# A two-layer encoder trunk with a top-2-of-8 mixture of experts: the first weight slot in halves, no end marker, the norm row in two parts, and TensorE's experts written out one by one

## The edit

The gain row of the first norm is loaded as one row of 4 KB, ahead of x, and spread over 128 partitions by two matmuls of `ones` into PSUM; before, a broadcast DMA wrote all 128 partitions. The first weight slot is loaded in two halves, and `high` and `low` are made of each half; the first tile's product begins with the first half of the slot (k 0 to 3) and the first half of its turned rows, and the second tile is turned in between. The gain row of the feed-forward norm is loaded in two parts, columns 0 to 767 as soon as groups C and A have used the row before it, the rest after group B, and `piece(1, 0)` comes before `piece_low(0, 1)`. The ranks of the router take two matmuls and two additions on VectorE in place of five matmuls. TensorE's seven loop items are written out one by one, with constants for addresses and waits, and it reads the count of extra items after the first item; the other engines keep their loops. The end marker's DMA and its wait are gone. (Left out of the diff: the lists of semaphore names.)

```diff
@@ -38,7 +38,7 @@
 V_HEADS = 8
 PROJ = COL_BU + 256
 QK_SLOTS = 5
-HN_FIRST = (2, 4)
+HN_FIRST = (4, 4)
 HN_BASE = (0, HN_FIRST[0] + 6)
 PIECES = 4
 TURNS = 9
@@ -199,7 +199,6 @@
         halves = cols(40)
         warmth = cols(6)
         own_row = cols(2)
-        end_mark = cols(2)
         slot_info = cols(3)
         slot_sum = cols(1)
         next_gate = cols(1)
@@ -309,7 +308,7 @@
             return low[:, r, :] if r < RAW else more_low[:, r - RAW, :]
 
         sems("high_ready", "slot_split", "slot_used", "tile0_done")
         sems("const_made", "const_chain", "dist_made", "masked", "ident_r_made", "router_high", "router_split", "qkg_scaled")
         sems("x_squared", "x_ms", "x_rs", "hn_ready", "turned", "turned_high", "turned_ready", "x_updated")
         sems("piece_ready", "piece_turned", "piece_high", "piece_split")
@@ -318,8 +317,8 @@
         sems("qk_turned", "qkT_a", "qkT_d", "scored", "score_in", "max_chain", "nm_ready", "p_ready", "esink_ready")
         sems("p_turned", "PT_a", "PT_d", "pv_done", "den_chain", "o_ready", "group_squared", "group_rs")
         sems("ff_silu", "ff_acted", "ff_turned", "ff_high", "ff_ready", "ff_done")
              "m_gathered", "m_res", "m_rows_psum", "m_rows_copied", "m_item_psum", "m_item_high", "m_item_ready")
         sems("m_silu", "m_acted", "m_turned", "m_part_high", "m_part_ready", "m_scattered", "m_delivered")
         sems("x_stored")
@@ -338,11 +337,13 @@
                     sp.wait_ge(s["slot_used"], last_there(j) + 1)
                 sp.dma_start(raw_at(j), src).then_inc(landed[raw_place(j)], LANDING)
 
+            sp.dma_start(gain[0:1, :], g_mix[0:1, :]).then_inc(s["first_gain_loaded"], LANDING)
             sp.dma_start(xr[:, 0, :], x[0:P, :]).then_inc(s["x0_loaded"], LANDING)
-            sp.dma_start(gain[:, :], g_mix[0].partition_broadcast(P)).then_inc(s["first_gain_loaded"], LANDING)
+            sp.dma_start(raw[:, raw_place(0), 0:SLOT // 2], w_in[0, 0][:, 0:SLOT // 2]).then_inc(s["first_half"], LANDING)
+            sp.dma_start(raw[:, raw_place(0), SLOT // 2:], w_in[0, 0][:, SLOT // 2:]).then_inc(landed[raw_place(0)], LANDING)
             sp.dma_start(xr[:, 1, :], x[P:2 * P, :]).then_inc(s["x1_loaded"], LANDING)
             for l in range(LAYERS):
-                for c in range(IN_SLOTS):
+                for c in range(1 if l == 0 else 0, IN_SLOTS):
                     send(BASE_IN[l] + c, w_in[l, c])
                 for c in range(OUT_SLOTS):
                     send(BASE_OUT[l] + c, w_out[l, c])
@@ -413,16 +414,17 @@
                     send_item(v + (EXPERTS - 1), expert_of(v), expert_of(v + 1))
             send_item(extra + (EXPERTS - 1), expert_of(extra), None)
 
-            sp.wait_ge(s["m_delivered"], extra + (EXPERTS - 1) + 2)
-            sp.dma_start(end_mark[0:1, 1:2], end_mark[0:1, 0:1]).then_inc(s["end_marked"], LANDING)
-            sp.wait_ge(s["end_marked"], LANDING)
-
 
         @block.gpsimd
         def _(pool):
             def load_gain(n):
-                row = (g_mix, g_out, g_ffn)[n % 3][n // 3]
+                row = (g_mix, g_out)[n % 3][n // 3]
                 pool.dma_start(gain[:, :], row.partition_broadcast(P)).then_inc(s["gain_loaded"], LANDING)
+
+            def load_ffn_gain(l, cut, ready, signal):
+
+                pool.wait_ge(s["hn_ready"], HN_BASE[l] + HN_FIRST[l] + ready)
+                pool.dma_start(gain[:, cut], g_ffn[l][cut].partition_broadcast(P)).then_inc(signal, LANDING)
 
             def load_params(l):
                 for to, src in ((relb[:, :, :], rel[l]), (wsT[:, :, :], w_s[l]), (bs, b_s[l]), (qkg, qk_gain[l]),
@@ -466,7 +468,6 @@
                            allow_small_or_imprecise_dtypes=True).then_inc(s["table_made"], 1)
             pool.wait_ge(s["table_made"], 5)
             pool.sem_inc(s["m_delivered"], 1)
-            nc.gpsimd.memset(end_mark[:, :], 0.0)
             pool.dma_start(wr[:, :], w_router).then_inc(s["router_loaded"], LANDING)
             chain = [0]
 
@@ -556,8 +557,9 @@
                 scale_b(l)
                 group_scale(l, GROUP_A)
                 normalise_b(l)
+                load_ffn_gain(l, slice(0, 768), 4, s["gain_loaded"])
                 group_scale(l, GROUP_B)
-                next_gain(3 * l + 2)
+                load_ffn_gain(l, slice(768, D), 6, s["gain2_loaded"])
                 if l + 1 < LAYERS:
 
                     pool.wait_ge(s["slot_used"], BASE_OUT[l] + 2)
@@ -656,6 +658,10 @@
             def high_to(m):
 
                 for j in range(at[0], m + 1):
+                    if j == 0:
+                        nc.scalar.activation(high[:, split_place(0), SLOT // 2:], raw_at(0)[:, SLOT // 2:], ACT.Copy)\
+                            .then_inc(s["high_ready"], 1)
+                        continue
                     act.wait_ge(landed[raw_place(j)], LANDING * landings(j))
                     if j >= SPLIT:
                         act.wait_ge(s["slot_used"], j - SPLIT + 1)
@@ -688,9 +694,6 @@
                 nc.scalar.activation(warmth[:, warmed[0]:warmed[0] + 1], halves[:, 0:1], function)
                 warmed[0] += 1
 
-            square_rows(0, lambda t: act.wait_ge(s[f"x{t}_loaded"], LANDING))
-            act.wait_ge(s["const_made"], 7)
-            nc.scalar.activation(ident_r[:, :], ident[:, :], ACT.Copy).then_inc(s["ident_r_made"], 1)
 
             def group_high(g, t, to, src, n):
 
@@ -701,9 +704,18 @@
             for l in range(LAYERS):
                 base, after = BASE_IN[l], BASE_OUT[l]
                 if l == 0:
-                    for t in range(TILES):
-                        turn_high(t, [(q, 2 * t + q) for q in range(2)])
-                        high_to(base + t)
+                    act.wait_ge(s["first_half"], LANDING)
+                    nc.scalar.activation(high[:, split_place(0), 0:SLOT // 2], raw_at(0)[:, 0:SLOT // 2], ACT.Copy)\
+                        .then_inc(s["first_high"], 1)
+                    turn_high(0, ((0, 0), (1, 1)))
+                    act.wait_ge(landed[raw_place(0)], LANDING)
+                    high_to(0)
+                    square_rows(0, lambda t: act.wait_ge(s["x0_loaded"], LANDING), (0,))
+                    turn_high(1, ((0, 2), (1, 3)))
+                    act.wait_ge(s["const_made"], 7)
+                    nc.scalar.activation(ident_r[:, :], ident[:, :], ACT.Copy).then_inc(s["ident_r_made"], 1)
+                    high_to(1)
+                    square_rows(0, lambda t: act.wait_ge(s["x1_loaded"], LANDING), (1,))
                     high_to(base + LEAD - 1)
                 else:
                     for q in range(2):
@@ -985,17 +997,23 @@
 
                 for j in range(at[0], m + 1):
                     dve.wait_ge(s["high_ready"], j + 1)
+                    if j == 0:
+                        nc.vector.tensor_tensor(low_at(0)[:, SLOT // 2:], raw_at(0)[:, SLOT // 2:],
+                                                high[:, split_place(0), SLOT // 2:].bitcast(F32), ALU.subtract)\
+                            .then_inc(s["slot_split"], 1)
+                        continue
                     nc.vector.tensor_tensor(low_at(j), raw_at(j),
                                             high[:, split_place(j), :].bitcast(F32), ALU.subtract)\
                         .then_inc(s["slot_split"], 1)
                 at[0] = max(at[0], m + 1)
 
-            def weighed_rows():
-
-                dve.wait_ge(s["first_gain_loaded"], LANDING)
-                for t in range(TILES):
-                    dve.wait_ge(s[f"x{t}_loaded"], LANDING)
-                    nc.vector.tensor_tensor(hn[:, t, :], xr[:, t, :], gain[:, :], ALU.mult).then_inc(s["hn_ready"], 1)
+            def weighed_rows(t):
+
+                dve.wait_ge(s["gain_spread"], 1)
+                dve.wait_ge(s[f"x{t}_loaded"], LANDING)
+                for q in range(2):
+                    cut = slice(512 * q, 512 * q + 512)
+                    nc.vector.tensor_tensor(hn[:, t, cut], xr[:, t, cut], ps[:, 6 + q, :], ALU.mult).then_inc(s["hn_ready"], 1)
 
             def turn_low(u, parts):
                 t = u % TILES
@@ -1027,10 +1045,15 @@
             for l in range(LAYERS):
                 base, after = BASE_IN[l], BASE_OUT[l]
                 if l == 0:
-                    weighed_rows()
-                    for t in range(TILES):
-                        turn_low(t, [(q, 2 * t + q) for q in range(2)])
-                        low_to(base + t)
+                    weighed_rows(0)
+                    dve.wait_ge(s["first_high"], 1)
+                    nc.vector.tensor_tensor(low_at(0)[:, 0:SLOT // 2], raw_at(0)[:, 0:SLOT // 2],
+                                            high[:, split_place(0), 0:SLOT // 2].bitcast(F32), ALU.subtract)\
+                        .then_inc(s["first_low"], 1)
+                    turn_low(0, ((0, 0), (1, 1)))
+                    weighed_rows(1)
+                    low_to(0)
+                    turn_low(1, ((0, 2), (1, 3)))
```

(58 more changed lines are left out.)

## What the kernel has to compute

```python
def reference(x, ...):
    for l in range(DEPTH):                                # DEPTH = 2
        h = rms_norm(x, g_mix[l])
        proj = jnp.matmul(h, w_in[l])                     # 1024 -> 2304
        aq, ak, av, bu, bv, cq, ck, cv = jnp.split(proj, IN_SPLITS, axis=-1)
        o_a = mixer_a(...)      # sliding-window attention with sinks
        o_b = mixer_b(...)      # gMLP gate over 128-position blocks
        o_c = mixer_c(...)      # chunk attention with a relative bias
        go = g_out[l]
        mix = jnp.concatenate([rms_norm(o_a, ...), rms_norm(o_b, ...), rms_norm(o_c, ...)], axis=-1)
        x = x + jnp.matmul(mix, w_out[l])
        h = rms_norm(x, g_ffn[l])
        if l % 2 == 0:
            x = x + swiglu(h, w_gate_d[i], w_up_d[i], w_down_d[i])    # 1024 -> 2816 -> 1024
        else:
            x = x + moe(h, w_router[i], w_gate_e[i], w_up_e[i], w_down_e[i])
    return x

def moe(h, w_router, wg, wu, wd):                         # 8 experts, 1024 -> 3584 -> 1024
    top_v, top_i = lax.top_k(jnp.matmul(t, w_router), TOP_K)          # TOP_K = 2
    combine = sum(one_hot(top_i) * softmax(top_v))
    y = sum over e of combine[:, e:e + 1] * swiglu(t, wg[e], wu[e], wd[e])
```

## Where the time went without the edit

| | |
|---|---|
| time, median of 3 runs (lowest to highest) | 1431.94 us (1430.32 to 1432.55) |
| the profiled execution: its own time, its span in the trace | 1430.32 us, 1428.4 us |
| TensorE (PE) busy | 1387.5 us, 97% of the span |
| VectorE (DVE), ScalarE (ACT), GpSimd (POOL) busy | 78%, 64%, 12% of the span |
| share of PE in the chain that ended last | 93% |
| mean granted TensorE clock | 0.991 of full speed |
| one loop item of the experts, on TensorE (560.61 to 682.15) | 121.54 us, all of it busy, DMA share 0.96 |

### Profiler output for the unedited kernel

The page is one execution under the profiler, slowest core; times in us unless marked ns, Lnnn a source line. Parts: engine busy times, 40 slices in busy tenths (PEclk is TensorE's granted clock), DMA queues, the critical chain, the costliest instruction groups (busy, mean ns, idle before and its releaser), DMA issues.

```text
span 1428.4 us, 19646 instructions
## 1 busy us (share of the span) xinstructions
PE 1387.5 (97%) x7290; PEld 1172.7 (82%) x7290; DVE 1110.6 (78%) x924; ACT 919.6 (64%) x755; POOL 177.2 (12%) x195
## 2 busy tenths in 40 slices
PE   6999999999989999999999999999999999998996
PEld 6998999989967888888888888888888888887885
DVE  5776444467678988988898898888889889887882
ACT  4555333445548776777777777777777777776772
POOL 4422000006037700000000000000000000000000
PEclk9999999999998999999999999999999999999998
DMA  9427555554238999999999899999999999999892
GB/s 377 167 87 258 182 178 177 177 176 163 91 132 335 362 362 352 402 362 372 362 388 374 346 396 361 354 387 370 382 340 398 361 347 404 363 371 359 339 365 62
DMA packets 61976, 433.59 MB, mean 304 GB/s; under 512 B 7123, under 2 KB 7123, under 8 KB 11107
## 3 DMA queue, kind: packets, MB, share of 16 engines
q1 hardware_dynamic: 57314, 415.79, 76.4%
q0 software_dynamic: 4608, 17.09, 3.9%
HBM read 425.51 MB, written 7.34 MB: 303 GB/s over the span
## 4 chain that ended last, share of the span: by engine, by line
PE 93%; DVE 3%; ACT 1%; DMA 1%; issue 1%; POOL 0%; SPq 0%; ACTq 0%; POOLq 0%; DVEq 0%
PE ps L1472 29%; PE ps L1474 29%; PE ps L1473 29%; PE ps L1838 2%; DVE low L988 1%; PE ps L1587 1%; PE ps L1809 1%; PE ps L1568 0%; DMA raw<-in_w_gate_e 0%; DVE relb L1081 0%; PE ps L1585 0%; DMA gain<-in_g_mix 0%; PE ps L1710 0%; PE ps L1557 0%; PE ps L1527 0%
## 5 line engine op out<-in xcount | busy, mean ns | idle before, releaser
L1389 DVE TENSOR_TENSOR low<-raw,high 128x2048 fp32r<-128x2048 f32 x309 | 703.0, 2290 | 119.8 <-ACT high L930 118.1
L930 ACT ACTIVATE high<-raw 128x2048 fp32r<-128x2048 f32 x310 | 595.1, 1920 | 203.3 <-PE ps L1474 122.3
L1472 PE MATMUL ps<-high,item_h 128*128 128x512 f32 x904 | 361.6, 400 | 5.1 <-issue 5.1
L1474 PE MATMUL ps<-high,item_l 128*128 128x512 f32 x904 | 357.3, 395 | 0.0
L1473 PE MATMUL ps<-low,item_h 128*128 128x512 f32 x840 | 332.0, 395 | 0.0
L1472 PEld LDWEIGHTS ps<-high,item_h 128*128 128x128 f32 x904 | 170.7, 189 | 43.3 <-issue 5.7
L1472 PE MATMUL ps<-high,part_h 128*128 128x512 f32 x520 | 206.0, 396 | 0.0
L1474 PE MATMUL ps<-high,part_l 128*128 128x512 f32 x520 | 205.4, 395 | 0.0
L1473 PE MATMUL ps<-low,part_h 128*128 128x512 f32 x520 | 205.2, 395 | 0.0
L1474 PEld LDWEIGHTS ps<-high,item_l 128*128 128x128 f32 x904 | 170.4, 189 | 40.1
L1473 PEld LDWEIGHTS ps<-low,item_h 128*128 128x128 f32 x840 | 158.5, 189 | 35.5
(11 more groups left out here) (243 smaller groups left out, 1401.2 us busy)
## 6 DMA issues: line engine op xcount, KB each, us to landing
raw<-in_w_down_e SPq DMA_DIRECT2D x112, 1024.0 KB, 5.3
raw<-in_w_gate_e SPq DMA_DIRECT2D x104, 1024.0 KB, 5.1
raw<-in_w_up_e SPq DMA_DIRECT2D x104, 1024.0 KB, 5.2
raw<-in_w_in SPq DMA_DIRECT2D x18, 1024.0 KB, 7.3
raw<-in_w_gate_d SPq DMA_DIRECT2D x11, 1024.0 KB, 4.9
raw<-in_w_up_d SPq DMA_DIRECT2D x11, 1024.0 KB, 5.0
raw<-in_w_down_d SPq DMA_DIRECT2D x11, 1024.0 KB, 5.0
raw<-in_w_out SPq DMA_DIRECT2D x8, 1024.0 KB, 5.0
```

The source lines that it names most:

```text
L930: nc.scalar.activation(high[:, split_place(j), :], raw_at(j), ACT.Copy)\
L1389: nc.vector.tensor_tensor(low_at(j), raw_at(j), high[:, split_place(j), :].bitcast(F32), ALU.subtract)\
L1472: nc.tensor.matmul(out_, xh, wh, start=start, stop=False)
L1474: return nc.tensor.matmul(out_, xl, wh, start=False, stop=stop)
```

## Forecast, written ahead of the run

TensorE, busy for 97% of the span, was taken to bound the kernel, so its idle time counts; 2 + 2.5 - 0.4 + 2 + 2.5 = 8.6 us gave 1423.3 us, range 1419.5 to 1427.

## Timing with the edit

Faster: a run takes 0.56% less time than it did.

The changed kernel took 1424.21 us (median of 5 runs, 1422.51 to 1426.06) against 1431.94 us before: 7.7 us or 0.54% less by the medians; the ratio over all runs on record, five of each kernel, is 0.9944 with a 95% interval of 0.9933 to 0.9956. Its profiled execution took 1422.72 us, with a span of 1420.9 us against 1428.4 us.

A forecast was written before the change was run, and what follows sets the result against it.

The forecast's parts named there:

- The end marker: End of the program: marker issued at 1424.22 us of 1428.4, partly the program's own end; removing it gives 2.5 us.
- The exit of the experts: TensorE's exit from the expert loop: the read moves behind the first item, the jump stays; 2 us of 5.3 taken back.
- one sum of 5.3 us: Cost of the expert loop's exit: TensorE's 3.65 us stop, plus nine matmuls in 3.75 us where 2.1 would do.
- the strongest way to a slower kernel: Written-out items: TensorE waits for instructions at six new boundaries, 6 x 5.3 = 32 us, about 1455 us; given little chance.
- The pieces: TensorE's three waits for VectorE's pieces, 3.4 us, go through piece(1, 0) coming earlier and an earlier gain row: 2.5 us.
- The earlier gain row: At the pieces: having the gain row earlier was the second reason given for the 2.5 us gain, beside the order.
- The start: First product near 10.5 us instead of 14.61 through halves; a stop for the second tile's rows leaves some 2 of 4 us.
- The router's ranks: Router, ahead of the first expert: the two additions on the ranks cost 0.4 us.

## Looking back

### Why the prediction held, and which of its steps missed

The forecast was 1423.3 us with a range of 1419.5 to 1427, by a sum of 8.6 us; the time was 1424.21, 7.7 us less than before. The main cause of the gain is that TensorE, which is busy for 97% of the time, gains time at three places: 2.3 us at the start, 2.7 us at the pieces of new rows behind the two mixers less 0.4 at the router, and 3.0 us at the exit of the experts in the compared traces (a shorter stop, 1.5 us, and a clock that did not fall behind it). The sum of these is 7.6 of the spans' 7.5 us. One step of the forecast missed whole, the end. Without its 2.5 us the sum would have been 6.1 us; that the measured 7.7 us lie close to 8.6 is in part luck, as the other terms came out larger, above all the one at the exit by the clock.

- **The end marker, forecast 2.5 us, gave nothing.** From ScalarE's last result to the end of the span there were 12.28 us with the marker and 12.40 without, and with the marker alone put back 12.39. The forecast took the 4.2 us from the marker's issue to the end as mostly the marker's. A marker is worth 1.6 us (three in a row were issued 1.6 us apart), and it runs beside GpSimd's closing drain (the instruction with which an engine's program ends in the trace) of 3.4 us, which starts once the last delivery has landed, as the marker does: in the kernel before SyncE was past the marker at 1425.9 us, and GpSimd's drain was over at 1428.1 of 1428.4. Only with three markers in a row did SyncE end last (1419.1 us against 1418.5 for the drain), and the stretch grew to 13.33 us. GpSimd's jumps over its three unused blocks count for 0.2 us; without them the stretch was 12.17 us. The step failed as it took the last row of the timeline for the last work before the end.
- **The exit of the experts, forecast 2 us, gave 1.1 to 1.4 us in four traces and 3.0 us in the profiled run of the change.** The reason given was right: the read of the count and the jump over the conditional block stand in series there, and only the read moves. The size was not: the part that always comes is smaller than 2 us. With the read put back at the exit and the items still written out, TensorE's stop was 3.71 us (3.65 before); with the read behind the first item and the other items in a loop it was 2.53 us, written out 2.17 to 2.50. With neither read nor block there was none. So the read's place counts, and the jump makes the rest: TensorE's sequencer, which takes its instructions in order, took 6.2 us over the jump before and 5.8 after the change, and TensorE went on 0.1 to 0.2 us behind its end; only the work already queued made the stop shorter than that. The read and what belongs to it take the sequencer 0.9 us ahead of the jump. Behind the first item the read costs nothing to be seen: the turned rows of the second and the third item, with the read between them, are 121.55 us apart, as in two loop items without a read before (121.54). The other 1.6 us are the clock. After a stop of 3.65 us the matmuls started 0.43 us apart for a while and then 0.23, the two levels 1.2 and 2.4 GHz; after a stop of 2.2 to 2.5 us they did so in four traces out of five whose TensorE read the count early, and in the profiled run of the change they didn't. The other runs of the changed kernel left no trace; their mean granted clocks, 0.994 in the one of 1422.51 us and 0.992 to 0.993 in those of 1424.21 to 1426.06, fit a clock that fell in three of the five, but don't show it. The forecast spoke of one sum of 5.3 us for both and didn't see that the second part may or may not come. The Trainium skill, TensorE: Matmul & The Clock Gate (Part 1: The HAM clock gate), says that the number of slow matmuls at a kernel's start differs from run to run of one kernel. In the middle of the kernel these traces show the like: behind the early read none in one, and seven to nine in each of the other four.
- **Writing out the items** was the strongest way to a slower kernel (32 us). It neither cost nor gave: 121.55 us an item both ways, while the instruction queue moved 0.97 MB instead of 0.56. The Trainium skill, Runtime: NRT & Kernel Launch (Instruction fetch mechanics), says that instructions are fetched ahead in order, and that a jump outside the page window stalls until its target is fetched. The traces agree for the jump over the block: in each of its 5.8 to 6.5 us one 16 KB transfer of the instruction queue starts and ends, the end 1.3 to 1.5 us before the jump is over; that the jump waits for it is likely, but not shown. The loop's jump back took the sequencer 0.08 to 0.26 us and stopped nothing, so writing the loop out, which that section says kernels prefer, brought nothing here.
- **The pieces, forecast 2.5 us, gave 2.7.** TensorE waited three times for a piece of new rows, 3.4 us in all, and after the change once, 1.2 us. (That is 2.2 us by the idle times; they count from the modelled end of the matmul before, 0.17 us later than the next would have started, and the two waits that are gone give that back as well.) The order of the work on VectorE did it alone: with only the order put back the three waits were there again, 3.6 us, and TensorE came 2.9 us later to the experts. The earlier gain row ended a wait of VectorE, 1.2 us in the first layer and 1.4 in the second, while TensorE still had products to do, so it took nothing off TensorE's waits. The forecast named it as a second reason for the gain, and that part was wrong.
- **The start, forecast 2 us, gave 2.3** in the compared traces (1.5 to 2.3 in the others). The first product started at 10.46 us, forecast near 10.5, against 14.61; nearly half was then taken back, as was foreseen: 1.0 us by the turns of the second tile and 0.8 by two short waits, for its split rows and for the second slot's low part. What held the first product before was ScalarE's rounded copy of the whole slot, for which VectorE stood idle for 1.1 us before it could make the low part.
- **The router's ranks, forecast -0.4 us, took 0.41.** Two additions of 0.2 us each stand ahead of the first item's gather. The three matmuls saved gave nothing: VectorE's copy of the ranks starts 2.45 us after the first of these matmuls in both kernels, right behind other work of VectorE.

### What to carry to other kernels

The last row of a timeline isn't the last thing before the end: before a tail operation is priced by what is left of the span after it, ask the trace for the rows of each engine's sequencer at the end of the program and see which comes last; putting two more of the operation in a row checks the answer. A stop without a waited-for engine is looked up the same way, in the rows of the lines with reads of registers and jumps. The read of a register that a jump needs cost 1.1 to 1.5 us right ahead of the jump and nothing an item of work earlier; moving it up brought what unrolling the loop did not. When an engine waits for a helper at a few places, the order of the helper's instructions can be worth more than an earlier load: ask which wait is the bottleneck's own.

### What the runs showed of the hardware

Reading the count from SBUF and then jumping stopped TensorE for 3.65 and 3.71 us, the jump alone for 2.17 to 2.53, and straight code not at all. The jump forward over one item of work (some 1,100 instructions) took its sequencer 5.8 to 6.5 us, the loop's jump back over as many 0.08 to 0.26 us, and 2.7 to 3.9 us of queued matmuls hid part of the first. Whether TensorE's clock falls after a stop of 2.2 to 2.5 us isn't fixed by the program: in five traces with that stop it fell in four, for about 1.6 us of added time, which can be one part of why runs of the same kernel here lie up to 3.5 us apart (1422.51 to 1426.06). A 4-byte DMA with a wait for its landing repeated every 1.6 us. At the end of the program GpSimd's drain took 3.4 to 3.6 us in all eight traces, after the last DMA had landed, and three jumps over GpSimd's blocks took 45 ns each.
